# A two-layer encoder trunk on one core: the last products of each stage by half tiles, the norms in halves of 512 columns

**Trace summary.** The page is one execution under the profiler, slowest core; times in us unless marked ns, Lnnn a source line. Parts: engine busy times, 40 slices in busy tenths (PEclk is TensorE's granted clock), DMA queues, the critical chain, the costliest instruction groups (busy, mean ns, idle before and its releaser), DMA issues.

```text
span 1663.0 us, 27193 instructions
## 1 busy us (share of the span) xinstructions
PE 1631.6 (98%) x8862; PEld 1405.1 (84%) x8862; DVE 1418.9 (85%) x1651; ACT 1175.6 (71%) x1487; POOL 183.9 (11%) x170
## 2 busy tenths in 40 slices
PE   8999999999999999999999999999999999999996
PEld 8989998888898999888888888888888888888885
DVE  6998757666689986599999998999999998989997
ACT  6676545444466854488888888888888878888884
POOL 1634000000044311000000000000000000000101
PEclk9999999999999999999999999999999999999999
DMA  9945656666574456499999999999999999999993
GB/s 303 246 149 152 203 153 190 189 189 189 150 193 134 147 165 205 141 366 393 374 394 379 366 391 384 373 381 387 373 383 381 376 380 379 384 377 373 395 393 124
DMA packets 319818, 482.40 MB, mean 290 GB/s; under 512 B 15056, under 2 KB 162544, under 8 KB 319744
## 3 DMA queue, kind: packets, MB, share of 16 engines
q1 hardware_dynamic: 314752, 464.58, 80.6%
q0 software_dynamic: 4992, 16.88, 3.2%
HBM read 474.71 MB, written 6.69 MB: 289 GB/s over the span
## 4 chain that ended last, share of the span: by engine, by line
PE 88%; DVE 9%; ACT 1%; issue 1%; DMA 0%; POOL 0%; SPq 0%; DVEq 0%; ACTq 0%; POOLq 0%
PE bank L1263 26%; PE bank L1265 25%; PE bank L1264 25%; PE bank L1465 5%; DVE wlo L708 3%; PE bank L1466 2%; DVE cacc L835 2%; PE bank L1520 1%; PE bank L1392 0%; DMA raw<-in_w_in_dram 0%; DVE x_parts L798 0%; PE bank L1372 0%; ACT whi L420 0%; PE bank L1382 0%; PE bank L1512 0%
## 5 line engine op out<-in xcount | busy, mean ns | idle before, releaser
L708 DVE TENSOR_TENSOR wlo<-raw,whi 128x1024 fp32r<-128x1024 f32 x882 | 1068.3, 1241 | 166.0 <-ACT whi L420 154.4
L420 ACT ACTIVATE whi<-raw 128x1024 fp32r<-128x1024 f32 x882 | 927.8, 1060 | 281.0 <-PE bank L1265 204.9
L1263 PE MATMUL bank<-whi,br_ab 128*128 128x512 f32 x968 | 382.8, 395 | 0.3 <-DVE br_ab L1055 0.3
L1265 PE MATMUL bank<-whi,br_ab 128*128 128x512 f32 x968 | 377.8, 390 | 0.0
L1264 PE MATMUL bank<-wlo,br_ab 128*128 128x512 f32 x968 | 377.0, 389 | 0.0
L1265 PEld LDWEIGHTS bank<-whi,br_ab 128*128 128x128 f32 x968 | 181.9, 188 | 38.8
L1263 PEld LDWEIGHTS bank<-whi,br_ab 128*128 128x128 f32 x968 | 182.2, 188 | 36.2 <-issue 0.6
L1264 PEld LDWEIGHTS bank<-wlo,br_ab 128*128 128x128 f32 x968 | 182.4, 188 | 36.0
L1263 PE MATMUL bank<-whi,br_c 128*128 128x512 f32 x528 | 207.1, 392 | 0.2 <-DVE br_c L1009 0.2
L1263 PE MATMUL bank<-x_parts,whi 128*128 128x256 f32 x704 | 201.9, 287 | 4.6 <-DVE x_parts L798 2.4
L1264 PE MATMUL bank<-wlo,br_c 128*128 128x512 f32 x528 | 205.8, 390 | 0.0
(11 more groups left out here) (250 smaller groups left out, 1642.7 us busy)
## 6 DMA issues: line engine op xcount, KB each, us to landing
raw<-in_moe_w_gate_dram SPq DMA_DIRECT2D x224, 512.0 KB, 5.6
raw<-in_moe_w_up_dram SPq DMA_DIRECT2D x224, 512.0 KB, 6.3
raw<-in_moe_w_down_dram SPq DMA_DIRECT2D x224, 512.0 KB, 5.6
raw<-in_w_in_dram SPq DMA_DIRECT2D x104, 512.0 KB, 4.2
raw<-in_ffn_w_gate_dram SPq DMA_DIRECT2D x22, 512.0 KB, 4.2
raw<-in_ffn_w_up_dram SPq DMA_DIRECT2D x22, 512.0 KB, 3.9
raw<-in_ffn_w_down_dram SPq DMA_DIRECT2D x22, 512.0 KB, 3.6
raw<-in_w_out_dram SPq DMA_DIRECT2D x16, 512.0 KB, 4.2
```

What stands on the lines that cost most here:

```text
L420: act.activation(whi[:, u % SPLIT, :], raw[:, u % RAW, :], ACT.Copy).then_inc(hi_made, 1)
L708: dve.tensor_tensor(wlo[:, u % SPLIT, :], raw[:, u % RAW, :], whi[:, u % SPLIT, :], ALU.subtract).then_inc(lo_made, 1)
L1263: pe.matmul(out_ap, a[0], b[0], start=first, stop=False)
L1265: return pe.matmul(out_ap, a[1], b[0], start=False, stop=last)
```

**Old kernel.**

- median of 3 runs: 1665.56 us
- the profiled execution: 1664.59 us, span 1663.0 us
- mean granted TensorE clock: 0.993
- busy: PE, DVE, ACT, POOL: 98%, 85%, 71%, 11%
- chain that ended last: PE, DVE, ACT, issue: 88%, 9%, 1%, 1%
- norm 1, norm 2, norm 3 lie at about: 240 to 252 us, 437 to 446 us, 671 to 684 us

**Reference program.**

```python
h = x
for layer in range(DEPTH):                      # DEPTH = 2
    xn = rms_norm(h, mix_norm_g[layer])
    a = xn @ w_in[layer]
    merged = (sigmoid(g0) * conv_branch(a) + sigmoid(g1) * sgu_branch(a)
              + sigmoid(g2) * attn_branch(a))
    h = h + merged @ w_out[layer]
    xn = rms_norm(h, ffn_norm_g[layer])
    if layer % 2 == 0:
        h = h + swiglu(xn, ...)                 # dense, 2816 wide
    else:
        h = h + moe_swiglu(xn, router, ...)     # top 2 of 8 experts, 3584 wide
return rms_norm(h, final_norm_g)
```

**Modification.** The last four products (k = 4 to 7) of the output projection of a mixing stage were taken tile by tile, two halves of 512 columns in each k; now each half of a tile is finished over all k before the next one. Each half has a semaphore increment of its own (`half_made`), and addition, square and scaling go by halves. The order of VectorE, of ScalarE and of TensorE's transposes is rewritten for this, the places of three unit copies move, and the counts of `keep_warm` change. Norm 0 squares whole tiles and scales halves.

```diff
@@ ScalarE
-            def norm_sums(n, tiles=(0, 1)):
...
+            def half_sum(n, i, half):
+
+                c = slice(half * 512, (half + 1) * 512)
+                act.wait_ge(h_ready, 4 * (n - 1) + 2 * i + half + 1)
+                act.activation(xn_tok[:, i, c], h[:, i, c], ACT.Square,
+                               accum_out=small[:, 2 * half + i:2 * half + i + 1]).then_inc(sumsq, 1)
...
             def after_mix(layer):
 
-                norm_sums(2 * layer + 1, (0,))
-                for u in range(3):
-                    split_hi(MIX_BASE[layer] + MIX_UNITS + 2 + u)
-                norm_sums(2 * layer + 1, (1,))
+                n, u = 2 * layer + 1, MIX_BASE[layer] + MIX_UNITS + 2
+                half_sum(n, 0, 0)
+                half_sum(n, 0, 1)
+                half_sum(n, 1, 0)
+                split_hi(u)
+                half_sum(n, 1, 1)
+                split_hi(u + 1)
 
             mix(0)
             after_mix(0)
             norm_hi(1, pcol(0, C_FFNG, 8))
+            split_hi(FFN_BASE + 4)
             split_hi(FFN_BASE + AHEAD)
...
-            norm_sums(2)
+            for i in range(NT):
+                for half in range(2):
+                    half_sum(2, i, half)
...
             for i in range(NT):
-                act.wait_ge(xg_ready, i + 1)
+                act.wait_ge(xg_ready, 2 * i + 2)
                 act.activation(tok_hi[:, i, :], xn_tok[:, i, :], ACT.Copy).then_inc(tok_hi_s, 1)
...
+            split_hi(MOE_BASE + 4)
             act.wait_ge(gap_ready, 1)
@@ VectorE
+                    dve.wait_ge(sumsq, 2 + 4 * (n - 1) + 2 * i + 2)
+                    dve.tensor_scalar(root[:, i, 1:2], small[:, i:i + 1], small[:, 2 + i:3 + i], D * EPS,
+                                      ALU.add, ALU.add).then_inc(sum_ready, 1)
+                dve.wait_ge(sum_ready, 2 * n + i + 1)
+                order.mark(dve.tensor_scalar(root[:, i, 0:1], root[:, i, 1:2], -16.0, None, ALU.mult))
...
+            def scale_half(n, i, half):
+
+                c = slice(half * 512, (half + 1) * 512)
+                if n < 3:
+                    dve.tensor_scalar(xn_tok[:, i, c], h[:, i, c], rms[:, i:i + 1], None, ALU.mult)\
+                       .then_inc(xn_ready, 1)
+                else:
+                    if i == half == 0:
+                        dve.wait_ge(wide_loaded, 32)
+                    dve.scalar_tensor_tensor(xn_tok[:, i, c], h[:, i, c], rms[:, i:i + 1], g_ffn_b[:, c],
+                                             ALU.mult, ALU.mult).then_inc(xg_ready, 1)
...
+            def add_to_h(n, i, half):
+
+                if i and half:
+                    dve.wait_ge(unit_used, (MIX_UNITS, FFN_BASE + FFN_UNITS, MIX_BASE[1] + MIX_UNITS)[n - 1])
                 else:
-                    dve.wait_ge(unit_used, last_unit + 1)
...
+                    dve.wait_ge(half_made, 3 * (n - 1) + 2 * i + half + 1)
+                part = h[:, i, half * 512:(half + 1) * 512]
+                dve.tensor_tensor(part, bank[4 + 2 * i + half][:, :], part, ALU.add).then_inc(h_ready, 1)
...
             def after_mix(layer):
 
-                last_unit = MIX_BASE[layer] + MIX_UNITS - 1
-
-                def tile_1():
-                    add_to_h(1, 2 * layer, last_unit)
-                    split_lo(last_unit + 3)
-
-                add_to_h(0, 2 * layer, last_unit)
-                norm_scale(2 * layer + 1, tile_1)
+                n = 2 * layer + 1
+                add_to_h(n, 0, 0)
+                add_to_h(n, 0, 1)
+                shifted_sum(order, n, 0)
+                refine_root(order, n, 0)
+                scale_half(n, 0, 0)
+                scale_half(n, 0, 1)
+                add_to_h(n, 1, 0)
+                split_lo(MIX_BASE[layer] + MIX_UNITS + 2)
+                add_to_h(n, 1, 1)
+                shifted_sum(order, n, 1)
+                refine_root(order, n, 1)
+                scale_half(n, 1, 0)
+                scale_half(n, 1, 1)
...
-            for i in range(NT):
-                add_to_h(i, 1, FFN_BASE + FFN_UNITS - 1)
-            norm_scale(2)
+            add_to_h(2, 0, 0)
+            add_to_h(2, 0, 1)
+            add_to_h(2, 1, 0)
+            shifted_sum(order, 2, 0)
+            add_to_h(2, 1, 1)
+            refine_root(order, 2, 0)
+            scale_half(2, 0, 0)
+            shifted_sum(order, 2, 1)
+            scale_half(2, 0, 1)
+            refine_root(order, 2, 1)
+            scale_half(2, 1, 0)
+            scale_half(2, 1, 1)
@@ TensorE
                 if n == 2:
-                    keep_warm(16)
+                    keep_warm(5)
                 for i in range(NT):
-                    if n < 3:
-                        pe.wait_ge(xn_ready, 2 * n + i + 1)
-                    else:
-                        pe.wait_ge(xg_ready, i + 1)
                     for k in range(KD):
-                        if n % 2 and i == 0 and k == 4:
-
-                            keep_warm(6)
-                            pe.wait_ge(h_ready, 2 * n)
+                        if n and i == 0 and k == 4:
+
+                            keep_warm(1)
+                            pe.wait_ge(h_ready, 4 * n)
+                        if k % 4 == 0:
+                            if n < 3:
+                                pe.wait_ge(xn_ready, 4 * n + 2 * i + k // 4 + 1)
+                            else:
+                                pe.wait_ge(xg_ready, 2 * i + k // 4 + 1)
...
                     if i == 0:
-                        keep_warm((2, 10, 2, 12)[n])
+                        keep_warm((2, 6, 2, 6)[n])
...
                 for i in range(NT):
-                    for k in range(4, KD):
-                        w = unit(base + 64 + k, 1)
-                        pe.wait_ge(mrg_lo_s, 4 * layer + k // 2 + 1)
-                        ins = by_token(k, w, [mrg_hi, mrg_lo], False, k == KD - 1, tiles=(i,))
-                        if i:
-                            ins.then_inc(unit_used, 1)
...
+                        for k in range(4, KD):
+                            w = unit(base + 64 + k, 1)
+                            pe.wait_ge(mrg_lo_s, 4 * layer + k // 2 + 1)
+                            ins = half_of_tile(i, n, k, w, [mrg_hi, mrg_lo], False, k == KD - 1)
+                            if i and n:
+                                ins.then_inc(unit_used, 1)
+                        if not (i and n):
+                            ins.then_inc(half_made, 1)
```

More of the change, by code:

```diff
@@ L235, in trunk @@
         root_made, sum_ready = sem("root_made"), sem("sum_ready")
-        first_tile_made, h_ready = sem("first_tile_made"), sem("h_ready")
+        half_made, h_ready = sem("half_made"), sem("h_ready")
         conv_v, conv_p = sem("conv_v"), sem("conv_p")
@@ L420, in split_hi, with norm_sums_of_x @@
                 act.activation(whi[:, u % SPLIT, :], raw[:, u % RAW, :], ACT.Copy).then_inc(hi_made, 1)
-            def norm_sums(n, tiles=(0, 1)):
-                for i in tiles:
-                    if n == 0:
-                        act.wait_ge(x_loaded[i], 16)
-                    else:
-                        act.wait_ge(h_ready, 2 * (n - 1) + i + 1)
+            def norm_sums_of_x():
+                for i in range(NT):
+                    act.wait_ge(x_loaded[i], 16)
                     act.activation(xn_tok[:, i, :], h[:, i, :], ACT.Square,
                                    accum_out=small[:, i:i + 1]).then_inc(sumsq, 1)
+            def half_sum(n, i, half):
[3 more added lines that the diff above has]
+                               accum_out=small[:, 2 * half + i:2 * half + i + 1]).then_inc(sumsq, 1)
             def norm_hi(n, gain):
@@ L632, in gather_read @@
                     act.activation(slot_parts[0][:, k, :], bank[3][:, :], ACT.Copy).then_inc(slots_a, 1)
-            norm_sums(0)
+            norm_sums_of_x()
             for u in range(2):
@@ L760, in shifted_sum @@
             def shifted_sum(order, n, i):
[L762 to L765, removed]
+                if n == 0:
+                    dve.wait_ge(sumsq, i + 1)
+                    dve.tensor_scalar(root[:, i, 1:2], small[:, i:i + 1], D * EPS, None, ALU.add)\
+                       .then_inc(sum_ready, 1)
+                else:
[4 more added lines that the diff above has]
+                order.mark(dve.tensor_scalar(root[:, i, 0:1], root[:, i, 1:2], -16.0, None, ALU.mult))
             def refine_root(order, n, i):
@@ L773, in refine_root, with norm_of_x @@
                 order.link(dve.tensor_scalar(z, t, 48.0, z, ALU.add, ALU.mult))
-            def norm_scale(n, between=None):
-                shifted_sum(order, n, 0)
-                for i in range(NT):
-                    refine_root(order, n, i)
-                    if i == 0 and not between:
-                        shifted_sum(order, n, 1)
-                    if n < 3:
[L783 to L792, removed]
+            def scale_half(n, i, half):
[8 more added lines that the diff above has]
```

(51 more changed lines are left out.)

**After the run.** The changed kernel takes 1667.01 us (median of 20 runs, 1666.21 to 1668.81), the kernel before in the same runs 1664.57 us (20 runs, 1660.83 to 1665.87). The two profiled executions lie 1.7 us apart (spans of 1663.0 and 1664.7 us). One of the 11 runs of the later experiment with the warming matmuls of before took 6843.27 us, for a reason that nothing here shows, and its ratio leaves that run out; without it the median would be 1665.82 us and not 1665.96 us.

A forecast was written before the change was run, and what follows sets the result against it. TensorE, busy 98% of the span, was taken as the bound, so only the short stretches between stages count: 1.4 + 0.5 - 0.75 = about +1.2 us. The forecast time was 1667.2 us, range 1663 to 1672.

The forecast's parts named there:

- the mechanism: After mixing stages, VectorE's split waits for ScalarE's copy before the last half addition; after the dense FFN, halves shorten the chain.
- the three stages: Stretches where TensorE waits without products, after each mixing stage and after the dense FFN; together about +1.2 us.
- Second mixing stage: Chain up to the router: copy and split delay the last half addition, halved scaling gives back part; +1.4 us.
- First mixing stage: Chain behind the first mixing stage: the same delay, with the shorter plain scaling; +0.5 us.
- Dense FFN: Chain after the dense FFN: first half square starts one addition earlier and the 0.74 us scaling is halved; -0.75 us.
- The clock as a risk: Fewer warming matmuls: clock falls earlier behind routing or in another transition, products take twice the time; +3 to +5 us each.
- The strongest counter-case: Copy and split fit idle time, three transitions gain 1 to 1.5 us, half clock shortens; about 1661.5 us; faster 0.12.

**Why the prediction was right in its verdict and small in its sum.**

The prediction was 1667.2 us, a change that doesn't count, and the kernel takes 1667.01 us, 0.16% above the 1664.57 us of the kernel before. The verdict holds, and the mechanism holds in the two mixing stages; in the dense FFN it doesn't (below). The sum that stood behind the forecast, +1.2 us, was about half of what the three stages changed by (+2.20 us in the trace, +2.4 us by the medians). That the absolute time was met so closely owes something to chance: the forecast started from 1665.56 us, 1 us above the longer series of the kernel before, and ended 0.4 us above its own sum.

**The main cause.** Behind each mixing stage VectorE is told to split one weight unit before it adds the last half tile, and ScalarE's copy of that unit stands behind the third half square. In norm 3 VectorE idles 1.74 us for the copy and spends 1.22 us on the split, and the last half addition starts 2.82 us after the last product's start, against 0.42 us before the change; in norm 1 it is 2.29 against 0.43 us. With the copy alone moved ahead of the third half square the kernel took 1663.25 us instead of 1667.01 us; with copy and split both behind the norm, 1662.88 us. Both are faster than the kernel before by a little (1665.11 us beside them; ratio 0.9990, 0.9981 to 0.9999), so working in halves is a small gain that this order turned into a loss.

The chain in norm 3 of the changed kernel, in order of time (start, length, what):

```profile
677.33 0.18 ACT xn L433
677.52 0.95 ACT whi L420
678.47 0.03 issue
678.50 1.22 DVE wlo L719
679.72 0.61 DVE h L830
```

And in the kernel before, from the addition behind the last product to the root:

```profile
676.77 1.30 DVE h L810 x2
...
678.10 1.16 ACT xn L429 x2
...
679.28 0.17 DVE root L763
```

The unit's copy and split, which the norm doesn't need, are links of the chain. Before the change the split (677.98 to 679.20) lay beside ScalarE's square and wasn't on it. Each engine took its instructions in the order written, though VectorE had data for the last addition from about 677.2 on. The Trainium skill, "TensorE: Matmul & The Clock Gate", section "Step-by-step: what each phase is for", says of reordering that TensorE is the only engine that does it. VectorE agrees here, with 1.74 us of idle time in front of a ready addition, and so does ScalarE: it was idle for 3.55 us ahead of its third half square in norm 3, though with one line moved the same copy began 1.56 us before the last product.

**Second mixing stage, forecast +1.4 us: +1.55 us.** The steps up to the last square came as forecast. Taken from the last product's start, the last half addition was expected to start at 2.85 us and started at 2.82 us, and the last square was expected to end at 4.25 us and ended at about 4.3 us. Of the scaling nothing came back: its two halves took 1.42 us where the whole had taken 1.28 us. Against before: the wait +2.40, one addition fewer -0.61, the shorter square -0.42, the roots +0.06, scaling to router +0.12.

**First mixing stage, forecast +0.5 us: +0.88 us. This term was mis-sized.** The wait adds 1.86 us and the roots 0.06; the addition gives back 0.60, the square 0.42, the scaling 0.27 instead of the half of 0.75 that was counted. And the first two transposes took 0.70 us on the chain instead of 0.46 us, at a granted clock that had fallen (0.58 from their start at 250.38 to the end of the stage), which the forecast held as a risk and not as a term. With the warming matmuls of before the stage took 0.25 us less.

**Dense FFN, forecast -0.75 us: -0.23 us. This was the larger miss, and the step given for the gain isn't the one that made it.** The forecast had the first half square start one addition earlier and the scaling halved. Taken from the last product's start, the first square did start 0.58 us sooner (0.31 us instead of 0.89), and the first tile's transposes 0.69 us sooner (3.69 instead of 4.38). But the next stage waits for the second tile, and GpSimd's power for that tile started 0.15 us later (3.83 instead of 3.68): VectorE now does the last addition between the first tile's root steps, and scales a half of that tile ahead of the second tile's sum. The power itself was shorter, which nobody had counted. This is the power for the second tile, before the change and after it:

```profile
441.50 1.05 POOL L1675 TENSOR_TENSOR rms<-root,minus_half 128x1 f32<-128x1 f32 x1 [0.83 <-DVE root L763]
```

```profile
442.19 0.55 POOL L1713 TENSOR_TENSOR rms<-root,minus_half 128x1 f32<-128x1 f32 x1 [1.32 <-DVE root L779]
```

These 0.50 us and the halved scaling (0.27 us) had the first half of the second tile scaled about 0.6 us sooner than the whole tile before. That this came near the forecast is luck. TensorE then gave most of it away, because its clock had fallen and it was still at the first tile's transposes and the warming matmuls. The changed kernel's TensorE in norm 2:

```profile
442.05 0.67 PE L1331 MATMUL bank<-ident,xn 128*128 128x128 f32 x4 [2.18 <-DVE xn L796]
442.55 0.39 PE L1632 MATMUL bank<-ident 128*128 128x128 f32 x2
442.85 0.63 PE L1331 MATMUL bank<-ident,xn 128*128 128x128 f32 x4
443.31 0.96 PE L1632 MATMUL bank<-ident 128*128 128x128 f32 x4
444.07 1.91 PE L1331 MATMUL bank<-ident,xn 128*128 128x128 f32 x8
```

Four warming instructions took 0.96 us where they had taken 0.61 us before, and eight transposes 1.91 us where they had taken 1.09 us. With the warming matmuls of before the clock was 1.00 there and the stage took 7.50 us, 0.61 us below the kernel before, close to the forecast in size.

**The clock as a risk, priced at +3 to +5 us each time.** It came, in norms 1 and 2, and cost 0.25 and 0.38 us. Where the copy and split stood behind the norm it cost more in norm 2, 1.28 us (8.79 us against 7.51 us with the warming matmuls of before). The price was too high all the same: the fall came where TensorE runs transposes and warming matmuls and waits for VectorE much of the time, so that a slower matmul lengthens the chain only by the few that stand on it.

**The strongest counter-case, 1661.5 us if copy and split fit into idle time.** It didn't come with the order as written. With copy and split moved behind the norm the kernel took 1662.88 us, 2.2 us below the kernel before beside it, about half of the 4.1 us that the counter-case had below its own starting point: norms 1 and 3 gained 1.19 and 0.83 us, and norm 2 lost 0.68 us.

What stays open is the stretch behind the router. In the profiles the gathering took between 5.05 and 6.83 us and its granted clock was 0.50 to 0.74, and no edit here isolates what decides that. Open too is whether the fewer warming matmuls gain or lose once the order is mended: with them the kernel took 1662.88 us and with those of before 1663.64 us, and the intervals of the two ratios overlap.

**What to carry to other kernels.**

When work is cut into halves to shorten a chain, read again what stands in each engine's queue between the halves: a 1.2 us filler that was free beside a 1.2 us square costs its length, and the wait for its input, once it stands ahead of the last piece. Put fillers where the trace shows the engine waiting for another one behind the last piece, and put their producer well ahead. Warming matmuls stand in the same queue as the transposes: too few let the clock fall, and too many delay the next transposes, so their number has to be set again whenever the gap changes.

**What the runs showed of the hardware.**

Half the columns isn't half the time. A square of 1024 columns with its accumulator read took 1.18 us up to the next engine's start, one of 512 columns 0.76 us; a scaling took 0.75 us whole and 0.48 us in half.

In norm 1 the mean granted clock was 0.79 in the changed kernel, whose TensorE stood idle for 1.98 us before its second group of transposes, and 1.00 in the two kernels with the same 1 and 6 warming matmuls and a shorter wait (the copy moved ahead, or copy and split moved behind). Idle time alone doesn't decide it: in norm 3 of the changed kernel TensorE stood idle for 2.51 us at the same place, and the clock stayed at 1.00. In norm 2, with the same code in all three, it was 0.82, 0.81 and 0.80, yet the stage took 7.88, 8.79 and 8.05 us: the fall came at other points of the stage. The Trainium skill, "TensorE: Matmul & The Clock Gate", section "What's actually happening", calls the monitor's window free-running, so that equal code can meet it at different points; the three lengths of norm 2 agree with that, but don't prove it.

GpSimd's power for the second tile in norm 2 took 1.05 us before the change, while VectorE scaled a whole tile beside it, and 0.55 us after it, beside a half. In norm 0 it was 1.06 us before and 0.56 us after. The other six powers of the kernel before and all eight of the changed one took 0.55 to 0.58 us.
